# Hybrid decoder layer on eight cores: buffers in the gate weights' space, a sooner second recurrence, an output half by columns, gate and bias matmuls a step later, softmax by blocks, first weights in two pieces

## Chip, cores, metric

One Trainium2 chip, all 8 of its cores, one program on each. The metric is the device time in microseconds of the slowest core, from one launch.

## What is computed

The layer has 512 tokens of 2048 channels, one batch and one layer. Cut to what matters:

```
h = rmsnorm(x, norm_g)
q, k, v, f, z_attn, x_lru, z_lru = split(h @ w_in)         # 8 heads of 128; LRU 1024 channels
log_f = log_sigmoid(f + b_f)
# causal attention per head with the bias cumsum(log_f)[t] - cumsum(log_f)[s]
attn = rmsnorm(softmax(q @ k.T * scale + bias) @ v, attn_norm_g) * silu(z_attn)
u = causal_conv4(x_lru) + conv_b
r, i = sigmoid(block_diag(u, w_rg) + b_rg), sigmoid(block_diag(u, w_ig) + b_ig)
a = exp(-8 * r * softplus(-lam));   g = sqrt(1 - a*a) * i * u
h_t = a_t * h_{t-1} + g_t                                  # the recurrence, a scan over tokens
lru = rmsnorm(h, lru_norm_g) * silu(z_lru)
out = rmsnorm(x + concat(attn, lru) @ w_out, final_norm_g)
```

## The kernel before

Each core owns 64 tokens, 16 in each block of 128. What needs all tokens (the LRU input path, its gates and scan) every core computes in full, channels on partitions, for all 512 tokens; what belongs to a token (q, z, the scores' rows, the output) it computes for its own 64. Keys and values are never formed: the query is multiplied by the key weights (`keys`), turned, and multiplied by x (`scores`); the probabilities are multiplied by x (`weigh`) and the result by the value weights (`values`).

**The stream.** All large inputs are "units" of 128 x 1024 floats, in the order that `stream()` writes down: x 0 to 7 with XA 0 to 7 (input weights of LRU channels 0 to 511) and 12 of 16 Q units between; XB 0 to 7 (channels 512 to 1023) with the rest of Q and ZL 0 to 15; the gate weights gA and gB; KT k with ZA k-1; OL 0 to 13; xn and V; OL 14, 15; OA 0 to 15. SyncE issues their DMAs in this order into slots; `place()` (line 142) gives each unit the slot free longest, and the slots open in steps: 8 (raw_ring), 4 more behind XB 7 (raw_mid), 6 more when all of h has been picked (raw_late, in the space of u, r_gate and i_gate), 8 more when the scores are done (raw_last, in the space of x). A DMA into a used slot waits until its unit was used.

**Precision.** Products over full x are done as three passes of fp32r on a high and a low half: ScalarE writes the high half (`split_hi`), VectorE the low (`lo_part`), TensorE runs lines 417 to 419. Products with the own 64 tokens are fp32, two of 64 columns side by side (`own_step`, line 449; `values`, 692; `out_step`, 703).

**Order of the work.** TensorE's order is written out by hand (lines 460 to 744). ScalarE, POOL and VectorE walk the same stream: at unit n each does `split_hi` or `lo_part` of unit n and then what `after(kind, i)` lists for unit n - 4. Engines meet only through semaphores, and each does its list strictly in order. So what an engine does next depends on the list, and a wait in it holds all that stands behind it.

**The start.** The first x and XA units come in halves of 512 columns; ScalarE and VectorE split them at once (`HEAD`, lines 780 to 786 and 1174 to 1182).

**First recurrence group** (channel blocks 0 to 3, while XB streams): TensorE runs gate(t, 0) and gate(t, 1) in banks 6 and 7, ScalarE their sigmoids (`gate_sigmoid`), POOL i*u (`gate_input`), ScalarE exp and tanh (`decays`), POOL a*a (`square_decay`), VectorE `mult_square`, ScalarE `mult_sqrt`, POOL `drive`, VectorE the scan (`recur`, 1281), POOL `mask_h`. The gate of block 3 stands at the end of step s = 3, the turn of the query rows ahead of the own steps of s = 4, the bias matmul (537, from VectorE's scan neg_c) at s = 6; `keys(0)` waits for ScalarE's copy of that bias. Blocks 4 to 7 go the same way while KT and ZA stream (`gates_b`, `decays` at ZA 6 to 9, scans at ZA 11 and 12, `pick_h` 1287 at ZA 13). VectorE's `norm_x` (1223) of blocks 4 to 7 stands behind the first group's scans and the low half of gB. Bank 6 is used by every turned key: `turn_keys(k)` waits for `qk_lo_part(k - 1)` on VectorE (1311) and for ScalarE's `copy_keys`.

**Softmax** (behind ZA 15): VectorE goes through reading, shifting, capping and row maxima, each for the four blocks of 512, 384, 256 and 128 columns (1424 to 1445), and waits between; ScalarE then does the exponentials; VectorE scales (1452); TensorE turns (663) after eleven OL steps.

**Output.** Each half has 1024 of the 2048 columns. OL and OA units of a half are summed over 8 steps into one bank each. `add_out` (1319) adds the second half in two pieces of 256 of the 512 columns (each row of the bank holds two halves by partition), both when all 8 steps are done; ScalarE squares each; TensorE sums (743); then root, scale, store.

## Time and profile before

| | us |
|---|---|
| median of 3 runs | 314.31 |
| lowest, highest | 314.19, 334.87 |
| the profiled execution's own time | 314.21 |
| its span, slowest core (5) | 312.5 |
| spans of the 8 cores | 309.7 to 312.5 |
| busy on core 5: TensorE, VectorE, ScalarE, POOL | 292.5, 147.1, 139.6, 97.0 |
| moved by DMA | 79.04 MB, mean 253 GB/s |

The span runs from the first to the last instruction of a core. All times in timelines are from the span's start, on core 5 unless said. The numbers L... are lines of the kernel before. A matmul of fp32 is two records. Times in brackets are idle time of the engine just ahead of an instruction, with what ended it.

### The profile page before, as it was taken

The numbers are of one execution on the slowest core, as the hardware profiler recorded it, in microseconds if no ns is written. First come the engines' busy times: TensorE is split into PE (matmuls) and PEld (weight loads), VectorE is DVE, ScalarE is ACT, GpSimd is POOL, SyncE is SP. The second block draws the span as 40 slices with busy tenths as digits, with TensorE's granted clock in tenths as the row PEclk, the third lists the DMA queues.
The fourth block names the chain that finished last, engine by engine and source line by source line (L and its number), as shares of the span: only waits on it lengthen the run. The fifth ranks groups of instructions, "written<-read, shape, count | busy, mean of one in ns | idle before, by whom it ended". The sixth has DMA issues, their size and how long they took to land.

```text
span 312.5 us, 4330 instructions; the slowest of 8 cores (309.7 to 312.5 us)
## 1 busy us (share of the span) xinstructions
PE 292.5 (94%) x1684; PEld 198.4 (64%) x1684; DVE 147.1 (47%) x201; ACT 139.6 (45%) x224; POOL 97.0 (31%) x77
## 2 busy tenths in 40 slices
PE   0699999999999989999999999999899999999991
PEld 0586666654676657666466877777734998998331
DVE  0667533337951911598688304458387332120202
ACT  2846642325207337911664476653436643443002
POOL 5267344400362526697016323186000000000010
PEclk9999999999999999999999999999999999999998
DMA  5999757988298365666799997879799999999932
GB/s 100 341 309 311 299 202 269 296 249 264 69 268 232 93 221 195 201 201 201 214 295 321 352 275 217 273 272 265 209 299 276 357 331 306 300 339 337 340 149 67
DMA packets 23540, 79.04 MB, mean 253 GB/s; under 512 B 2784, under 2 KB 2912, under 8 KB 23520
## 3 DMA queue, kind: packets, MB, share of 16 engines
q1 hardware_dynamic: 22768, 77.34, 77.8%
q10 hardware_dynamic: 752, 1.43, 1.8%
...
## 4 chain that ended last, share of the span: by engine, by line
PE 87%; DVE 6%; DMA 3%; ACT 2%; issue 1%; SPq 0%; ACTq 0%; DVEq 0%
PE bank L417 16%; PE bank L418 14%; PE bank L419 14%; PE bank L449 13%; PE bank L703 6%; PE bank L692 5%; PE bank L559 4%; DMA raw_ring<-in_XA 3%; PE bank L571 3%; PE bank L603 2%; PE bank L605 2%; PE bank L606 2%; PE bank L493 1%; DVE h_own L1287 1%; PE bank L494 1%; DVE u L1281 1%
## 5 line engine op out<-in xcount | busy, mean ns | idle before, releaser
L417 PE MATMUL bank<-xT,w_hl_ring 128*128 128x512 f32 x128 | 52.4, 409 | 10.5 <-DVE w_hl_ring L1182 10.5
L418 PE MATMUL bank<-xT,w_hl_ring 128*128 128x512 f32 x128 | 50.9, 398 | 0.0
L419 PE MATMUL bank<-xT,w_hl_ring 128*128 128x512 f32 x128 | 50.8, 397 | 0.0
L449 PE MATMUL bank<-raw_ring,own_g 128*64 128x512 f32 x164 | 40.1, 601 | 0.0
L417 PEld LDWEIGHTS bank<-xT,w_hl_ring 128*128 128x128 f32 x128 | 24.7, 193 | 23.7 <-DVE w_hl_ring L1182 10.5
L1070 POOL TENSOR_TENSOR u_hl<-u,u_hl 128x512 fp32r<-128x512 f32 x8 | 16.3, 2032 | 63.5 <-ACT u_hl L751 63.5
L1066 POOL TENSOR_TENSOR sq_sum<-sq_sum,sq 128x512 f32<-128x512 f32 x15 | 25.7, 1712 | 29.9 <-ACT sq L751 28.6
L1164 DVE TENSOR_TENSOR w_hl_ring<-raw_ring,w_hl_ring 128x1024 fp32r<-128x1024 f32 x15 | 19.2, 1280 | 27.1 <-ACT w_hl_ring L751 27.1
L419 PEld LDWEIGHTS bank<-xT,w_hl_ring 128*128 128x128 f32 x128 | 24.6, 192 | 5.4
L418 PEld LDWEIGHTS bank<-xT,w_hl_ring 128*128 128x128 f32 x128 | 24.8, 193 | 4.9
L1134 POOL TENSOR_TENSOR y<-y,gain_out 128x512 f32<-128x512 f32 x1 | 1.3, 1272 | 82.4 <-ACT junk L751 82.4
L1311 DVE TENSOR_TENSOR qk_lo<-bank,qk_hi 128x512 fp32r<-128x512 f32 x16 | 11.0, 690 | 29.5 <-ACT qk_hi L751 29.5
L751 ACT ACTIVATE G<-bank,param 128x512 f32<-128x512 f32 x16 | 11.0, 688 | 26.1 <-PE bank L419 26.1
L751 ACT ACTIVATE w_hl_ring<-raw_ring 128x1024 fp32r<-128x1024 f32 (+1 forms) x17 | 17.1, 1003 | 9.7 <-DMA raw_ring<-in_XB 5.1
L417 PE MATMUL bank<-pT_hi,xn_hl_ring 128*128 128x512 f32 (+1 forms) x64 | 21.0, 328 | 0.0
L418 PE MATMUL bank<-pT_lo,xn_hl_ring 128*128 128x512 f32 (+1 forms) x64 | 20.6, 322 | 0.0
L419 PE MATMUL bank<-pT_hi,xn_hl_ring 128*128 128x512 f32 (+1 forms) x64 | 20.6, 322 | 0.0
L449 PEld LDWEIGHTS bank<-raw_ring,own_g 128*64 128x64 f32 x164 | 10.5, 136 | 15.8 <-issue 14.5
L1235 DVE SCALAR_TENSOR_TENSOR u<-decay,param,u 128x512 f32<-128x512 f32 x24 | 19.6, 869 | 0.0
L751 ACT ACTIVATE xT<-raw_ring,param 128x512 fp32r<-128x512 f32 x16 | 10.8, 715 | 16.9 <-DMA raw_ring<-in_x 12.3
L603 PE MATMUL bank<-xT,qk_hi 128*128 128x512 f32 (+2 forms) x48 | 17.5, 365 | 0.0
L1156 DVE SCALAR_TENSOR_TENSOR xT<-raw_ring,param,xT 128x512 fp32r<-128x512 f32 x14 | 9.9, 748 | 15.4 <-ACT xT L751 15.4
...
## 6 DMA issues: line engine op xcount, KB each, us to landing
...
```

The lines of the kernel that those rows point to most:

```text
L417: nc.tensor.matmul(dst, a_hi, b_hi, start=start, stop=False)
L418: nc.tensor.matmul(dst, a_hi, b_lo, start=False, stop=False)
L419: return nc.tensor.matmul(dst, a_lo, b_hi, start=False, stop=stop)
L449: mm = nc.tensor.matmul(bank[rows, b, :], own_g[:, k, :], raw(n)[:, g * S:(g + 1) * S], start=k == 0, stop=k == KC - 1)
L603: nc.tensor.matmul(dst, q1, xT_hi[:, k, 0:n], start=k == 0 and j > 0, stop=False, skip_group_check=True)
L692: mm = nc.tensor.matmul(bank[rows, 2, b * P:(b + 1) * P], G[:, k % 2, h, :], raw(n)[:, h * P:(h + 1) * P], start=k == 0 and b == 0, stop=k ...
L703: mm = nc.tensor.matmul(bank[rows, OUT_BANK[kind][half], :], (mixL if kind == "OL" else mixA)[:, k, :], raw(n)[:, g * S:(g + 1) * S], star ...
L751: return nc.scalar.activation(dst, src, f, **kw)
L1066: nc.gpsimd.tensor_tensor(sq_sum[:], sq_sum[:], sq[:, k % 2, :], ALU.add).then_inc(sq_added, 1)
L1070: nc.gpsimd.tensor_tensor(u_hl[:, 1, :], u[:, t % GROUP, :], u_hl[:, 0, :].bitcast(F32), ALU.subtract).then_inc(u_split, 1)
L1164: ins = nc.vector.tensor_tensor(lo[:, 0:cols], src[:, 0:cols], hi[:, 0:cols].bitcast(F32), ALU.subtract)
L1235: nc.vector.scalar_tensor_tensor(out=u[:, g, :], in0=decay[:, g, 4 - back:4 - back + S], scalar=col(V_CONVW, (CONV_W - 1 - back) * NH + t) ...
```

## The change

1. `HEAD_PARTS`: the first half of XA 0 is loaded and split as 128 and 384 columns; TensorE waits for the second part at its second group of three.
2. gate(3) moves from the end of s = 3 to behind XB 4; the query turn moves behind the own steps of s = 4; the bias matmul from s = 6 to s = 7, there behind XB 7 and ahead of the own steps. ScalarE's query and bias copies move by one unit.
3. `begin_u(7)` moves from KT 0 to KT 1 on ScalarE.
4. `gate_hl` and `u_hl` share a region with three new slots, raw_gates, used from KT 12 on, once all gates are done. Late slots open in pairs: two at the last scan, two at the last mask, two at the last pick.
5. The second group's exponentials, roots, drives, scans, masks and picks come one to three units sooner and are spread.
6. The softmax ahead of the exponentials goes block by block, with semaphores for each block.
7. The second half of OA is not summed in 8 steps of 512 columns but in three passes over all 8 units, of 256, 128 and 128 columns, in banks 1, 2 and 5; each piece is added and squared when its pass is done.

```diff
-PIECES = ((0, slice(0, S)), (1, slice(0, S // 2)), (1, slice(S // 2, S)))
+PIECES = ((0, slice(0, S)), (1, slice(0, 2 * P)), (1, slice(2 * P, 3 * P)), (1, slice(3 * P, S)))
+PIECE_BANK = (1, 2, 5)
...
+HEAD_PARTS = ((slice(0, P), slice(P, S)), (slice(S, UNIT),))
...
-    opens = [(AT["XB", 7] + RAW + 1, AT_MID), (AT["ZA", 13] + AT_LATE + 1, AT_LATE),
-             (AT["ZA", 15] + AT_LAST + 1, AT_LAST)]
-    sizes = {AT_MID: RAW_MID, AT_LATE: RAW_LATE, AT_LAST: RAW_LAST}
+    opens = [(AT["XB", 7] + RAW + 1, AT_MID, RAW_MID), (AT["KT", 6] + AT_GATES, AT_GATES, RAW_GATES),
+             (AT["KT", 13] + AT_LATE, AT_LATE + 4, 2), (AT["KT", 13] + AT_LATE + 2, AT_LATE, 2),
+             (AT["KT", 14] + AT_LATE + 4, AT_LATE + 2, 2), (AT["ZA", 15] + AT_LAST + 1, AT_LAST, RAW_LAST)]
...
-        gate_hl = own("gate_hl", [P, 2, UNIT], F32R)
+        at_gates = region(8 * UNIT + 8 * S)
+        gate_hl = sb("gate_hl", [P, 2, UNIT], at_gates, F32R)
+        u_hl = sb("u_hl", [P, 2, S], at_gates + 8 * UNIT, F32R)
+        raw_gates = sb("raw_gates", [P, RAW_GATES, UNIT], at_gates)
...
-                elif AT_LATE <= SLOT[n] < AT_LAST:
+                elif AT_GATES <= SLOT[n] < AT_LATE:
+                    sp.wait_ge(gates_done, 4 * GROUP)
+                elif AT_LATE <= SLOT[n] < AT_LATE + 2:
+                    sp.wait_ge(h_masked, 2 * GROUP)
+                elif AT_LATE + 2 <= SLOT[n] < AT_LATE + 4:
                     sp.wait_ge(h_picked, 2 * GROUP)
+                elif AT_LATE + 4 <= SLOT[n] < AT_LAST:
+                    sp.wait_ge(h_ready, 2 * GROUP)
                 elif SLOT[n] >= AT_LAST:
                     sp.wait_ge(scores_done, 1)
                 if n in HEAD:
...
-                    sp.dma_start(raw(n)[:, 0:S], args[kind][i][:, 0:S]).then_inc(head_loaded[HEAD.index(n)], 16)
-                    if n == HEAD[1]:
+                    if n == HEAD[0]:
+                        sp.dma_start(raw(n)[:, 0:S], args[kind][i][:, 0:S]).then_inc(head_loaded[0], 16)
+                    else:
+                        sp.dma_start(raw(n)[:, 0:P], args[kind][i][:, 0:P]).then_inc(head_loaded[1], 16)
+                        sp.dma_start(raw(n)[:, P:S], args[kind][i][:, P:S]).then_inc(head_loaded[2], 16)
...
-                    if n in HEAD:
-                        pe.wait_ge(head_lo, 2 * kk + 2)
                     for t in range(GROUP):
+                        if n in HEAD and (t == 0 or kk == 0 and t == 1):
+                            pe.wait_ge(head_lo, 5 if kk else 2 + t)
...
                 if s == 4:
+                    gate(3, 0, 6)
+                    gate(3, 1, 7)
+                if s == 7:
+                    pe.wait_ge(c_ready, 1)
+                    nc.tensor.matmul(bank[:, 6, :], head_of_row[:], neg_c[:], start=True, stop=True
+                                     ).then_inc(bias_done, 1)
+                for kind, i in OWN_B[s]:
+                    own_step(kind, i, 4 if kind == "Q" else 5)
+                if s == 4:
                     pe.wait_ge(q_copied, 1)
                     pe.wait_ge(gate_read, 2 * GROUP)
                     turn(zq, 7, q_turned)
-                for kind, i in OWN_B[s]:
-                    own_step(kind, i, 4 if kind == "Q" else 5)
...
-                if s == 3:
-                    gate(3, 0, 6)
-                    gate(3, 1, 7)
...
-                if s == 6:
-                    pe.wait_ge(c_ready, 1)
-                    nc.tensor.matmul(bank[:, 6, :], head_of_row[:], neg_c[:], start=True, stop=True
-                                     ).then_inc(bias_done, 1)
...
-            for i in range(16):
+            for i in range(NH):
...
-            for piece in range(3):
+            for (_, c), b in zip(PIECES[1:], PIECE_BANK):
+                for k in range(NH):
+                    n = AT["OA", NH + k]
+                    pe.wait_ge(raw_loaded[SLOT[n]], 16 * LOADS[n])
+                    for g, rows in enumerate(ROWS):
+                        mm = nc.tensor.matmul(bank[rows, b, c], mixA[:, k, :],
+                                              raw(n)[:, g * S + c.start:g * S + c.stop], start=k == 0,
+                                              stop=k == NH - 1)
+                mm.then_inc(piece_done, 1)
+            for piece in range(len(PIECES)):
...
                 act.wait_ge(*((head_loaded[0], 16) if kk == 0 else (raw_loaded[SLOT[HEAD[0]]], 16)))
-                activate(xT_hi[:, kk, :], raw(HEAD[0])[:, half], ACT.Copy, scale=col(V_G, kk)).then_inc(head_hi, 1)
-                act.wait_ge(*((head_loaded[1], 16) if kk == 0 else (raw_loaded[SLOT[HEAD[1]]], 16)))
-                activate(unit_hi_lo(HEAD[1])[0][:, half], raw(HEAD[1])[:, half], ACT.Copy).then_inc(head_hi, 1)
+                activate(xT_hi[:, kk, :], raw(HEAD[0])[:, kk * S:(kk + 1) * S], ACT.Copy, scale=col(V_G, kk)
+                         ).then_inc(head_hi, 1)
+                for part in HEAD_PARTS[kk]:
+                    act.wait_ge(*((head_loaded[2 if part.start else 1], 16) if kk == 0
+                                  else (raw_loaded[SLOT[HEAD[1]]], 16)))
+                    activate(unit_hi_lo(HEAD[1])[0][:, part], raw(HEAD[1])[:, part], ACT.Copy).then_inc(head_hi, 1)
...
-                if (kind, i) == ("ZL", 7):
+                if (kind, i) == ("ZL", 8):
...
-                if (kind, i) == ("ZL", 13):
+                if (kind, i) == ("ZL", 14):
...
-                if (kind, i) == ("KT", 0):
-                    begin_u(6)
-                    begin_u(7)
+                if (kind, i) in (("KT", 0), ("KT", 1)):
+                    begin_u(6 + i)
...
-                if kind == "ZA" and 6 <= i < 10:
-                    decays(i - 2)
-                if (kind, i) in (("ZA", 10), ("ZA", 11)):
-                    mult_sqrt(2 * i - 16)
-                    mult_sqrt(2 * i - 15)
+                if (kind, i) in (("ZA", 6), ("ZA", 8)):
+                    decays(GROUP if i == 6 else GROUP + 3)
+                if (kind, i) == ("ZA", 7):
+                    decays(GROUP + 2)
...
+                if (kind, i) == ("ZA", 6):
+                    decays(GROUP + 1)
+                if (kind, i) in (("ZA", 8), ("ZA", 9)):
+                    mult_sqrt(2 * i - 12)
+                    mult_sqrt(2 * i - 11)
...
-                if kind == "ZA" and 6 <= i < 10:
-                    square_decay(i - 2)
+                if (kind, i) == ("ZA", 6):
+                    square_decay(GROUP)
+                    square_decay(GROUP + 1)
+                if (kind, i) in (("ZA", 7), ("ZA", 8)):
+                    square_decay(i - 1)
...
-                if (kind, i) == ("ZA", 12):
-                    for t in range(GROUP, 2 * GROUP):
-                        mask_h(t)
+                    mask_h(2 * i - 16)
+                    mask_h(2 * i - 15)
...
+            def read_scores(j):
+                b, at = score_at[j]
+                n = (j + 1) * P
+                if j == 0:
+                    nc.vector.tensor_copy(row(0), bank[:, b, at:at + P]).then_inc(first_read, 1)
+                    dve.wait_ge(first_read, 1)
+                    step(nc.vector.tensor_tensor(row(0), bank[:, b, at + P:at + 2 * P], row(0), ALU.add))
+                nc.vector.tensor_tensor(row(j), row(0) if j == 0 else bank[:, b, at:at + n], rstd_x[:, 0:n], ALU.mult
+                                        ).then_inc(block_read[j], 1)
+            def shift_scores(j):
+                dve.wait_ge(block_read[j], 1)
+                nc.vector.scalar_tensor_tensor(out=row(j), in0=row(j), scalar=neg_cq[:, j:j + 1],
+                                               in1=bias[:, 0:(j + 1) * P], op0=ALU.subtract, op1=ALU.add
+                                               ).then_inc(block_shifted[j], 1)
+            def cap_scores(j):
+                dve.wait_ge(block_shifted[j], 1)
+                last = row(j)[:, j * P:(j + 1) * P]
+                nc.vector.tensor_tensor(last, last, cap[:], ALU.min).then_inc(block_capped[j], 1)
+            def max_scores(j):
+                dve.wait_ge(block_capped[j], 1)
+                nc.vector.tensor_reduce(neg_max[:, j:j + 1], row(j), AX_X, ALU.max, negate=True).then_inc(maxed, 1)
...
-                dve.wait_ge(*used(("OA", NH * half + NH - 1)))
+                if half:
+                    dve.wait_ge(piece_done, piece)
+                else:
+                    dve.wait_ge(*used(("OA", NH - 1)))
...
+                if (kind, i) == ("ZA", 10):
+                    recur(GROUP + 1)
...
-                if (kind, i) == ("ZA", 13):
-                    for t in range(GROUP, 2 * GROUP):
-                        pick_h(t)
+                    recur(GROUP)
+                if (kind, i) == ("ZA", 10):
+                    recur(GROUP + 2)
+                    recur(GROUP + 3)
+                if (kind, i) in (("ZA", 11), ("ZA", 12)):
+                    pick_h(2 * i - 18)
+                    pick_h(2 * i - 17)
...
+                    read_scores(3)
+                    read_scores(2)
+                    shift_scores(3)
+                    read_scores(1)
+                    cap_scores(3)
+                    shift_scores(2)
+                    max_scores(3)
+                    cap_scores(2)
+                    read_scores(0)
+                    shift_scores(1)
+                    max_scores(2)
+                    cap_scores(1)
+                    shift_scores(0)
+                    max_scores(1)
+                    cap_scores(0)
+                    max_scores(0)
```

What an engine has in a row shows best on ScalarE and VectorE. First ScalarE from the sigmoids of gate 3 (r_gate, i_gate from bank) to the split of the last XB unit, before:

```order
L751 ACTIVATE r_gate<-bank,param 128x512
L751 ACTIVATE i_gate<-bank,param 128x512
L751 ACT_TABLE_LOAD
L751 ACTIVATE decay<-r_gate,neg_s_110 128x512
L751 ACTIVATE r_gate<-r_gate,s_109 128x512
L751 ACTIVATE decay<-r_gate,neg_s_110 128x512
L751 ACTIVATE r_gate<-r_gate,s_109 128x512
L751 ACTIVATE q_all<-bank 128x4x2x64
L751 ACTIVATE decay<-r_gate,neg_s_110 128x512
L751 ACTIVATE r_gate<-r_gate,s_109 128x512
L751 ACTIVATE w_hl_ring<-raw_ring 128x1024
L751 ACTIVATE decay<-r_gate,neg_s_110 128x512
```

and with the change:

```order
L786 ACTIVATE r_gate<-bank,param 128x512
L786 ACTIVATE i_gate<-bank,param 128x512
L786 ACT_TABLE_LOAD
L786 ACTIVATE decay<-r_gate,neg_s_111 128x512
L786 ACTIVATE r_gate<-r_gate,s_110 128x512
L786 ACTIVATE decay<-r_gate,neg_s_111 128x512
L786 ACTIVATE r_gate<-r_gate,s_110 128x512
L786 ACTIVATE decay<-r_gate,neg_s_111 128x512
L786 ACTIVATE r_gate<-r_gate,s_110 128x512
L786 ACTIVATE w_hl_ring<-raw_ring 128x1024
L786 ACTIVATE q_all<-bank 128x4x2x64
L786 ACTIVATE decay<-r_gate,neg_s_111 128x512
```

The query copy (q_all) and the split of XB 6 (w_hl_ring) have changed places, and a third pair of exp and tanh stands ahead of both.

VectorE between the last query-side product (zs_L) and the picks (h_own), second recurrence group; qk_lo are the low halves of turned keys, r_gate the products of `mult_square`, u the scans. Before:

```order
L1275 SCALAR_TENSOR_TENSOR r_gate<-u,r_gate 128x512
L1311 TENSOR_TENSOR qk_lo<-bank,qk_hi 128x512 x2
L1275 SCALAR_TENSOR_TENSOR r_gate<-u,r_gate 128x512 x3
L1311 TENSOR_TENSOR qk_lo<-bank,qk_hi 128x512 x2
L1281 SCALAR_TENSOR_TENSOR u<-decay,i_gate 128x512 x2
L1311 TENSOR_TENSOR qk_lo<-bank,qk_hi 128x512 x2
L1281 SCALAR_TENSOR_TENSOR u<-decay,i_gate 128x512 x2
L1287 TENSOR_REDUCE h_own<-r_gate 128x64 x4
```

and with the change:

```order
L1319 SCALAR_TENSOR_TENSOR r_gate<-u,r_gate 128x512 x2
L1384 TENSOR_TENSOR qk_lo<-bank,qk_hi 128x512 x2
L1319 SCALAR_TENSOR_TENSOR r_gate<-u,r_gate 128x512 x2
L1325 SCALAR_TENSOR_TENSOR u<-decay,i_gate 128x512
L1384 TENSOR_TENSOR qk_lo<-bank,qk_hi 128x512
L1325 SCALAR_TENSOR_TENSOR u<-decay,i_gate 128x512
L1384 TENSOR_TENSOR qk_lo<-bank,qk_hi 128x512
L1325 SCALAR_TENSOR_TENSOR u<-decay,i_gate 128x512 x2
L1331 TENSOR_REDUCE h_own<-r_gate 128x64 x2
L1384 TENSOR_TENSOR qk_lo<-bank,qk_hi 128x512 x2
L1331 TENSOR_REDUCE h_own<-r_gate 128x64 x2
L1384 TENSOR_TENSOR qk_lo<-bank,qk_hi 128x512 x2
```

The scans stand one or two pairs of turned keys sooner and single between their low halves, and the four picks in a row are now two and two.

ScalarE at the first keys (qk_rows are the key copies, u the starts of a convolution, qk_hi the first turned key). Before:

```order
L751 ACTIVATE bias<-bank 128x512
L751 ACTIVATE zq<-bank,rstd_own 128x512
L751 ACTIVATE qk_rows<-bank 128x512
L751 ACTIVATE u<-decay,param 128x512 x2
L751 ACTIVATE qk_rows<-bank 128x512
L751 ACTIVATE qk_hi<-bank 128x512
```

and with the change:

```order
L786 ACTIVATE bias<-bank 128x512
L786 ACTIVATE zq<-bank,rstd_own 128x512
L786 ACTIVATE qk_rows<-bank 128x512
L786 ACTIVATE u<-decay,param 128x512
L786 ACTIVATE qk_rows<-bank 128x512
L786 ACTIVATE u<-decay,param 128x512
L786 ACTIVATE qk_hi<-bank 128x512
```

The last u start has moved behind the second key copy.

## Rows read from the trace of the kernel before

**Rows 1.** Spans of the cores with their mean granted clock.
```profile
core 6: 309.7 us, clock 0.994
```

**Rows 2.** Waits of TensorE on core 5: total us, times, longest us.
```profile
PE bank L417 <- DVE w_hl_ring L1182: 10.5, 1, 10.5
PE bank L417 <- issue: 0.8, 1, 0.8
PE bank L571 <- DVE qk_lo L1311: 0.8, 1, 0.8
PE bank L571 <- ACT qk_rows L751: 0.6, 1, 0.6
PE bank L663 <- DVE probs L1452: 0.5, 1, 0.5
```

**Rows 3.** Timeline of core 5 (last row: core 6): start us, length us, engine, instruction, [idle before].
```profile
8.48 0.75 DVE L1177 SCALAR_TENSOR_TENSOR xT<-raw_ring,param,xT 128x512 fp32r<-128x512 f32 x1 [8.48 <-ACT xT L751]
...
9.13 0.63 ACT L751 ACTIVATE w_hl_ring<-raw_ring 128x512 fp32r<-128x512 f32 x1 [0.79 <-DMA raw_ring<-in_XA]
...
9.79 0.69 DVE L1182 TENSOR_TENSOR w_hl_ring<-raw_ring,w_hl_ring 128x512 fp32r<-128x512 f32 x1 [0.56 <-ACT w_hl_ring L751]
...
8.18 0.80 PE L417 MATMUL bank<-xT,w_hl_ring 128*128 128x512 f32 x1 [8.18 <-DVE w_hl_ring L1182]
```

**Rows 4.** Timeline of POOL and ScalarE around gate 3.
```profile
115.29 1.27 POOL L1070 TENSOR_TENSOR u_hl<-u,u_hl 128x512 fp32r<-128x512 f32 x1 [7.26 <-ACT u_hl L751]
...
117.64 0.69 ACT L751 ACTIVATE r_gate<-bank,param 128x512 f32<-128x512 f32 x1 [1.48 <-PE bank L419]
...
124.22 0.60 ACT L751 ACTIVATE q_all<-bank 128x512 f32<-128x512 f32 x1 [1.32 <-PE bank L456]
```

**Rows 5.** Timeline of VectorE and POOL, first recurrence group.
```profile
134.28 4.47 DVE L1281 TENSOR_TENSOR_SCAN u<-decay,i_gate 128x512 f32<-128x512 f32 x2
...
143.05 2.24 DVE L1160 TENSOR_TENSOR gate_hl<-raw_ring,gate_hl 128x1024 fp32r<-128x1024 f32 x1
146.21 2.73 DVE L1223 TENSOR_TENSOR decay<-bank,rstd_x 128x512 f32<-128x512 f32 x4 [0.93 <-PE bank L419]
...
137.63 8.81 POOL L1094 TENSOR_TENSOR r_gate<-u,own_mask 128x512 f32<-128x512 f32 x4
```

**Rows 6.** Chain of waits at the first keys: start, length, what.
```profile
150.94 0.89 PE bank L559 x8
...
152.34 1.51 ACT u L751 x2
```

**Rows 7.** Timeline of VectorE, second recurrence group.
```profile
212.43 2.71 DVE L1281 TENSOR_TENSOR_SCAN u<-decay,i_gate 128x512 f32<-128x512 f32 x2
215.06 3.86 DVE L1287 TENSOR_REDUCE h_own<-r_gate 128x64 f32<-128x512 f32 x4
```

**Rows 8.** Timeline of VectorE and ScalarE at the softmax.
```profile
231.20 1.67 DVE L1445 TENSOR_REDUCE neg_max<-probs 128x1 f32<-128x512 f32 x4
...
233.73 0.39 ACT L751 ACTIVATE probs<-probs,neg_max 128x128 f32<-128x128 f32 x1
```

**Rows 9.** Chain of waits: two V units; the last fourteen OA units.
```profile
250.42 1.96 PE bank L692 x32
...
292.51 12.19 PE bank L703 x56
```

**Rows 10.** Windows of core 5 (last but one: DMA share); core 2, last weights' issue and landing (core 2).
```profile
180.00:225.00 45.00, 44.20 (x315) 31.68 (x312) 21.00 (x27) 23.85 (x40) 17.25 (x13) 1.00 0.82 249
...
L407 SPq DMA_DIRECT2D raw_late<-in_OA x3: 1040/1370/1376, 282.5 to 285.0; - x3
...
DMA to landing us min/median/max: 17.9/17.9/18.1
```

**Rows 11.** Timeline of VectorE and TensorE behind the last matmul.
```profile
304.73 0.88 DVE L1319 SCALAR_TENSOR_TENSOR y<-bank,rstd_A,y 128x256 f32<-128x256 f32 x2 [6.06 <-PE bank L703]
...
306.41 0.38 PE L743 MATMUL bank<-ms_y,pair 128*128 128x2 f32 x2 [0.22 <-ACT junk L751]
```

93 lines of the change are left out of this document (39 added, 54 removed).

## The prediction

> **What bounds the kernel now.** I read, in this order, the spans of the cores, the waits of TensorE, the timelines around each wait, the chain of waits, and the DMA rows. The profiled execution took 314.21 us, its slowest core's span is 312.5, so 1.7 us lie around the span; the median of the runs shown, 314.31, is 0.1 above it. All sums below are made against 314.21. The reader is to see that TensorE sets the time almost alone: before its first matmul it waits 10.5 us, and between its first and last large matmul it stands still four times, 0.8, 0.8, 0.6 and 0.5 us, 2.7 us together [rows 2]. What comes ahead of the first matmul passes straight to the end: on core 6 the first matmul starts at 8.18 us and the span is 309.7, on core 5 at 10.54 and 312.5, so 2.4 us of later start come with 2.8 us of longer span [rows 1, 3]. Nothing between them absorbs a shift. So an edit is worth what it takes from the start, from one of those four holes or from the tail, and the DMA queue must keep pace with a TensorE that runs earlier: it is 0.82 busy from 180 to 225 us, and on core 2 the last weights are issued at 285.0 and need 17.9 us, so they land at 302.9 [rows 10], about when they are used.
>
> **First weights in two pieces.** On core 5 ScalarE starts the high half of the first weights at 9.13, having waited 0.79 for their landing, VectorE does the low half at 9.79, 0.69 us, and TensorE starts at 10.54 [rows 3]. With 128 columns instead of 512 the ScalarE step is 0.39 rather than 0.63 (an activation of 128 columns, [rows 8]); the VectorE step is about 0.31, an estimate from 0.69 for 512 columns [rows 3] and 0.88 for two of 256 [rows 11]. That gives 9.13 + 0.39 + 0.31 and the same small gaps, 9.9: a gain of 0.6. If the piece also lands earlier by the 192 KB that no longer stand in it (249 GB/s at 0.82 busy [rows 10] is some 300 GB/s for a full queue, so 0.6 us), VectorE is the limit, busy with the low half of x until 9.23 [rows 3], and TensorE starts at 9.6, a gain of 0.9. The other 384 columns must be ready by the second group of three matmuls; the first matmul alone takes 0.80 [rows 3], and ScalarE and VectorE need about 0.5 and 0.55 more, so they are there about 10.6, and TensorE wants them about 11. I take 0.8; the ends are 0.3, should the extra DMA issue or those 384 columns hold it up, and 0.9.
>
> **Gate matmuls, query turn and bias a step later.** The 0.8 us hole is the gate of channel block 3: it stands two own-token steps, 1.8 us, behind gate 2, while its input goes through ScalarE and then POOL, whose part runs from 115.29 to 116.56 [rows 2, 4]. Behind the 24 matmuls of XB 4 it waits for nothing, so 0.8 us go. But its sigmoids move too. ScalarE ran them at 117.64. The turn of the query rows stood behind the same 24 matmuls and was delivered at 124.22 [rows 4]; less the turn (0.5), the hole (0.8) and the six gate matmuls (1.4) that no longer stand ahead, and with the first gate half and its way to ScalarE (0.9; these three are estimates from the 1.0 us between the hole's end and 117.64), the new place is about 122.4, so 4.7 later. Behind them are queued on ScalarE: eight exponentials and tanhs, the split of XB 6, the query copy, four square roots, the split of XB 7. ScalarE's 1.32 us of waiting for the query turn [rows 4] disappears, so this queue ends 3.4 us later. VectorE's scans and the low half of the second gate weights hang on it: two scans 134.28 to 138.75, then on to 143.05 + 2.24 = 145.29, followed by 0.93 us of idleness before the four norms of XB, which waited for TensorE [rows 5]. Now this queue ends at 148.7. TensorE reaches the same point earlier, by the 0.8 and by the bias matmul, which now stands behind XB 7 (about 0.9, as an own-token step, [rows 9]), so VectorE becomes the late one. The cover of 0.93 is gone. From there: first norm 0.68 (2.73 for four), two u starts on ScalarE of 0.75 each (half of 1.51, [rows 6]), the bias copy 0.6 (as the query copy, [rows 4]): keys(0), which waits for that copy, can start at about 151.3. It started at 150.94 [rows 6] and TensorE itself arrives at 150.1. So here the 0.8 turns into a loss of 0.3 to 0.4.
>
> **One u start behind the key copy.** The 0.6 us hole is the first key turn, waiting for a copy that stands behind two u starts, 1.51 us [rows 2, 6]. One of them moves behind it: 0.75 us less on ScalarE, so the hole closes, counted from whenever keys(0) starts. The two together: minus 0.35 plus 0.75 is 0.4. The shift of 3.4 is made of many small steps that may overlap better, so I take 0.6. The ends: 1.4, if VectorE is in time after all, and a loss of 0.9, if nothing of the 4.7 is recovered.
>
> POOL and VectorE slow each other there: VectorE's scans take 2.23 us each beside POOL's masks of 2.2 (8.81 for four), against 1.36 each where POOL is mostly idle [rows 5, 7]. The Trainium skill (GPSIMD Engine Reference, Specifications) says that GpSimd shares its SBUF interface with VectorE and contends with VectorE instructions that have two SBUF inputs. By that rule the slow durations move along with the queue and the edit gains the 0.6 taken; with the durations of an idle POOL the queue would be 3 us shorter and the edit would gain 1.4, which is rival (a).
>
> **Recurrence sooner.** The second 0.8 us hole is the key turn behind VectorE's two scans (2.71) and four picks of h (3.86, until 218.92), which hold the low half of keys 14 [rows 2, 7]. Exponentials, square roots, scans and picks of the second group now come one to three steps sooner and are spread: two picks at step 11, two at step 12. The tightest new place is the second scan, third and fourth scans and two picks (about 6 us) between the low halves of keys 10 and 12, where it fills VectorE's time almost wholly; another is that square roots with their table load now stand ahead of key copies 10 and 11. Nothing more than some tenths should be late: 0.75 gained, ends 0 and 0.8.
>
> **Softmax by blocks.** VectorE's row maxima run 231.20 to 232.87, and the last, 128-column exponential starts at 233.73, because ScalarE has worked through three wider ones since the first maximum [rows 8]. By blocks the wide exponentials start some 2 us sooner, beside VectorE's remaining work, and the narrow one directly behind the last maximum at about 232.9: 0.8 less, of which some tenths may go to the waits inside VectorE. The hole is 0.5 [rows 2]; TensorE can't gain more. I take 0.5, ends 0.1 and 0.5.
>
> **Output half by columns.** The second half of the attention output was 8 steps of 0.87 (14 steps in 12.19), 6.97 us. Now: 8 pairs with 256 columns, 0.435 each if half a step, and 16 with 128 columns. That shape exists: eight such pairs take 1.96, 0.245 each [rows 9]. 3.48 + 3.92 = 7.4, 0.4 dearer (0.9 if the 256-column pairs cost 0.49, twice a narrow one). In return only 128 columns are left behind the last matmul. From 304.73, the add, to 306.41, the last sum, there were 1.68 us [rows 11]; with one add of about 0.31 and one square of 0.39 plus its read-out of 0.2 it is 0.9, 0.8 less. Three ready sums stand before the last on TensorE, so some of it may be lost. Net I take a gain of 0.2, ends a loss of 0.3 and a gain of 0.4.
>
> **Buffers.** Three slots in the gate space and the earlier late slots cost no engine time. Between 180 and 225 us 18% of the DMA time lies idle, 8 us [rows 10]; when the scores are done, V 2 and two xn units (1 MB) are issued that waited for this before, and what stood ahead of them has landed, where before the six late slots opened only with the last pick of h (218.9, [rows 7]), some 7 us ahead of that point. I estimate a lead of 2.4 MB or 7 us. This must pay for a new need: the 256-column pass wants all eight last units in 3.5 us instead of 7.
>
> **The sum.** 0.8 + 0.6 + 0.75 + 0.5 + 0.2 = 2.85, so 314.21 - 2.85 = 311.4 us, 0.9% less. A measurement of this kernel can tell about 2% from no change (below 308.0 or above 320.6); this lies inside.
>
> **Rivals.**
> (a) VectorE's queue in the first group is in time and both holes there close: 1.4 instead of 0.6, with 0.9 at the start, 0.8 for the recurrence, 0.5 for the softmax and 0.4 at the tail: 4.0, or 310.2 us. For it: the scans are much faster without POOL beside them [rows 5, 7]. Against it: POOL's work moves with them.
> (b) The queue moved behind gate 3 decides: keys(0) starts 1.5 us late where I have 0.35, so the two edits together lose 0.8, and the rest stands: 1.45 gained, 312.8 us. For it: cover of only 0.93 against a shift of 3.4 to 4.7 [rows 4, 5].
> (c) Slower than before: the last weights land as late as they do now. The column passes cannot finish the first until the last unit is there; then 0.44 + 3.92 us of matmuls follow. With a landing at 302.9 [rows 10] the last matmul ends at 307.3 instead of 304.7, less 0.8 in the tail: 314.21 + 1.8 = 316.0 us, and all that was gained before it is lost in this wait. It decides from a landing at 301.1 on, where the result is 314.2. Against it: the 7 us of lead counted above.
>
> **How the numbers follow.** Forecast 0.68, (a) 0.17, (b) 0.10, (c) 0.05. The forecast's own ends, which hardly all fall together, give 310.5 to 312.8; with (a), (b) and part of (c), and some tenths below (a), 309.9 to 313.8 leaves out less than 2 in 10. Faster by over 2% needs 6.2 us, more than all holes, start and tail offer: 0.01. Slower by over 2% needs two mishaps on top of (c): 0.02. Within: 0.97.
>
> **What would show it.** First matmul of the slowest core between 9.6 and 9.9; no hole ahead of gate 3, but a new wait of about 1.2 us before keys(0) for the bias copy; no hole at the first key turn, at the last ones and at the turn of the probabilities; last weights landed before 297; piece rows of 0.245 a pair; 0.9 us from last matmul to last sum. The prediction is wrong if a hole of a microsecond appears between 183 and 225 us, or if TensorE waits for weights in the column passes.

## The result and the profile after

The changed kernel takes 310.7 us (310.68 and 310.75 in two executions, the second is the profiled one) against 314.2: the ratio is 0.989, 95% interval 0.985 to 0.993. That is faster by 1.1%, within what I had called no change; forecast were 311.4 us and 0.9%. The medians over six executions of each are 331.0 us (changed) and 329.8 (before); the first lies outside my range of 309.9 to 313.8. In most executions of every kernel here some pairs of cores run at a mean granted clock of 0.94 or less and end 10 us or more later, so all comparisons below use only cores at 0.99 or more ("undisturbed cores"), mostly by their mean span.

By that measure the kernel before has 310.85 us (176 cores' spans), the changed one 307.38 (42): 3.47 less, plus or minus 0.32, if each core's span is taken as one draw. The spans of the profiled execution, first two and slowest core:

```profile
core 0: 308.3 us, clock 0.993
core 1: 306.2 us, clock 0.994
...
core 5: 309.0 us, clock 0.997
```

The waits of TensorE on core 5, the answer to [rows 2]:

```profile
PE bank L441 <- DVE w_hl_ring L1226: 9.9, 1, 9.9
PE bank L441 <- DVE w_hl_ring L1208: 0.8, 1, 0.8
PE bank L584 <- ACT bias L786: 0.8, 1, 0.8
PE bank L596 <- ACT qk_rows L786: 0.2, 1, 0.2
```

All four old holes are gone or nearly so (0.6 at the first key turn is now 0.2). Two new ones stand there: one ahead of the weights XA 2, that nobody had on the list, and the forecast one ahead of the first key matmuls.

The head and the new early hole, timeline of core 5, the answer to [rows 3]:

```profile
9.21 0.31 ACT L786 ACTIVATE w_hl_ring<-raw_ring 128x128 fp32r<-128x128 f32 x1 [1.20 <-DMA raw_ring<-in_XA]
...
9.56 0.29 DVE L1226 TENSOR_TENSOR w_hl_ring<-raw_ring,w_hl_ring 128x128 fp32r<-128x128 f32 x1 [0.65 <-ACT w_hl_ring L786]
...
22.24 1.06 ACT L786 ACTIVATE w_hl_ring<-raw_ring 128x1024 fp32r<-128x1024 f32 x1 [1.40 <-DMA raw_ring<-in_XA]
...
23.33 1.23 DVE L1208 TENSOR_TENSOR w_hl_ring<-raw_ring,w_hl_ring 128x1024 fp32r<-128x1024 f32 x1 [1.05 <-ACT w_hl_ring L786]
```

The first two rows are the 128-column steps, 0.31 and 0.29 us, where 0.39 and 0.31 were estimated. The last two are XA 2: ScalarE waited for its DMA until 22.24, so VectorE's half was ready at 24.6, and TensorE lost 0.9 us. Before the change, on the same core, ScalarE, VectorE and TensorE took XA 2 at these times:

```profile
20.55 1.06 ACT L751 ACTIVATE w_hl_ring<-raw_ring 128x1024 fp32r<-128x1024 f32 x1
...
21.89 1.22 DVE L1164 TENSOR_TENSOR w_hl_ring<-raw_ring,w_hl_ring 128x1024 fp32r<-128x1024 f32 x1
...
25.23 0.50 PE L417 MATMUL bank<-xT,w_hl_ring 128*128 128x512 f32 x1
```

VectorE's half was ready at 23.1, 2.1 us ahead of its use. So two things made the hole here: TensorE comes sooner, and XA 2 comes 1.7 us later (22.24, before 20.55).

The first keys, timeline of ScalarE, VectorE and TensorE, the answer to [rows 5, 6]:

```profile
147.32 2.47 DVE L1267 TENSOR_TENSOR decay<-bank,rstd_x 128x512 f32<-128x512 f32 x4
...
148.03 1.52 ACT L786 ACTIVATE u<-decay,param 128x512 f32<-128x512 f32 x2 [9.74 <-DVE decay L1267]
149.46 0.57 ACT L786 ACTIVATE bias<-bank 128x512 f32<-128x512 f32 x1
...
150.18 1.95 PE L584 MATMUL bank<-raw_ring,q_all 128*64 128x256 f32 x16 [0.78 <-ACT bias L786]
```

VectorE's norms are no longer preceded by idleness: its queue is late. ScalarE idles for 9.74 us, starts two u and only then copies the bias, for which TensorE waits 0.78 us.

The column passes and the tail, timeline of core 5, the answer to [rows 9, 11] (the first row begins the pass of 256 columns, the second the two of 128):

```profile
294.94 1.03 PE L772 MATMUL bank<-raw_last,mixA 128*64 128x256 f32 x8
...
298.39 0.61 PE L772 MATMUL bank<-raw_last,mixA 128*64 128x128 f32 x8
...
301.23 0.83 PE L772 MATMUL bank<-raw_ring,mixA 128*64 128x128 f32 x12
301.98 1.34 PE L778 MATMUL bank<-ms_y,pair 128*128 128x2 f32 x8
302.10 0.35 DVE L1396 SCALAR_TENSOR_TENSOR y<-bank,rstd_A,y 128x128 f32<-128x128 f32 x1 [1.40 <-PE bank L772]
302.49 0.31 ACT L786 ACTIVATE junk<-y 128x128 f32<-128x128 f32 x1 [1.34 <-DVE y L1396]
```

Before the change the last large matmuls ended 0.05 us ahead of the add at 304.73, as now they end 0.05 ahead of the one at 302.10:

```profile
301.93 2.74 PE L703 MATMUL bank<-raw_late,mixA 128*64 128x512 f32 x12
```

And the weights, windows of core 2 (the last but one column is the DMA share), the answer to [rows 10]:

```profile
280.00:290.00 10.00, 10.00 (x76) 5.86 (x77) 1.77 (x4) 2.75 (x6) 0.00 (x0) 1.00 0.73 231
290.00:294.00 4.00, 4.00 (x24) 1.36 (x21) 0.01 (x1) 0.00 (x0) 0.00 (x0) 1.00 0.00 0
```

By 290 us all weights are in on this core. The last packet of the queue ends between 286.8 and 290.7 us on the eight cores; before the change it ended between 297.2 and 302.5.

Where the 3.46 us of core 5's span (312.49 to 309.03) went, with the starts of TensorE's first own-token matmul, first key matmul and so on as marks (the last large matmul by its end):

| stretch | before | after | difference |
|---|---|---|---|
| start to first own-token matmul (first matmul 10.54, now 9.90) | 24.23 | 22.80 | -1.43 |
| to the first key matmul (the early hole, 0.9, lies in it) | 126.54 | 127.38 | +0.84 |
| to the first key turn | 3.62 | 2.96 | -0.66 |
| first to last key turn | 65.63 | 64.65 | -0.98 |
| last score matmul to turn of the probabilities | 10.72 | 10.20 | -0.52 |
| attention sum to the end of the last large matmul | 12.55 | 12.63 | +0.08 |
| from there to the end | 7.81 | 6.98 | -0.83 |

Two of these need a word. Of the first 1.43, 0.64 is the sooner first matmul; the other 0.79 is that TensorE reached its upper clock level 3.9 us behind its first matmul instead of 5.6 (last section), which no edit aimed at. And the last two rows come out otherwise with the start of the last large matmul as the mark, as the expectations of e4 and e11 count: +0.40 and -1.15. The last matmul itself lasts 0.59 us with 512 columns and 0.27 with 128, and these 0.32 go from one row to the other; the sum, -0.75, is the same.

### The profile page after: what moved, and what is told of

It is laid out like the page before. It is cut to its first block, busy times and chain, and to the rows that moved or that the text cites. A ratio compares the mean times of both kernels' runs of the same rounds, so it can differ in the third digit from the quotient of the medians.

```text
span 309.0 us, 4471 instructions; the slowest of 8 cores (306.2 to 309.0 us)
## 1 busy us (share of the span) xinstructions
PE 291.5 (94%) x1750; PEld 201.6 (65%) x1750; DVE 149.8 (48%) x203; ACT 140.5 (45%) x227; POOL 98.5 (32%) x77
## 3 DMA queue, kind: packets, MB, share of 16 engines
q10 hardware_dynamic: 752, 1.43, 1.8%
## 4 chain that ended last, share of the span: by engine, by line
PE 80%; ACT 5%; DMA 5%; DVE 4%; issue 3%; SPq 2%; DVEq 0%; ACTq 0%
PE bank L441 12%; PE bank L443 11%; PE bank L442 11%; PE bank L474 11%; PE bank L728 7%; PE bank L717 5%; DMA raw_ring<-in_XA 5%; PE bank L584 5%; PE bank L628 3%; PE bank L630 3%; PE bank L631 3%; PE bank L596 3%; PE bank L772 2%; ACT r_gate L786 2%; DVE u L1325 2%
## 5 line engine op out<-in xcount | busy, mean ns | idle before, releaser
L474 PE MATMUL bank<-raw_ring,own_g 128*64 128x512 f32 x168 | 41.1, 601 | 0.0
L786 ACT ACTIVATE w_hl_ring<-raw_ring 128x1024 fp32r<-128x1024 f32 (+3 forms) x18 | 17.3, 961 | 12.6 <-DMA raw_ring<-in_XA 6.4
L474 PEld LDWEIGHTS bank<-raw_ring,own_g 128*64 128x64 f32 x168 | 10.8, 136 | 16.5 <-issue 15.1
L442 PE MATMUL bank<-pT_lo,xn_hl_ring 128*128 128x512 f32 (+1 forms) x64 | 20.6, 322 | 0.0
L1200 DVE SCALAR_TENSOR_TENSOR xT<-raw_ring,param,xT 128x512 fp32r<-128x512 f32 x14 | 10.6, 797 | 12.0 <-ACT xT L786 12.0
```

The costliest lines, as they stand in the source:

```text
L442: nc.tensor.matmul(dst, a_hi, b_lo, start=False, stop=False)
L474: mm = nc.tensor.matmul(bank[rows, b, :], own_g[:, k, :], raw(n)[:, g * S:(g + 1) * S], start=k == 0, stop=k == KC - 1)
L786: return nc.scalar.activation(dst, src, f, **kw)
```

## Experiments

Each run stands with the mean span of its undisturbed cores and, with a 95% interval, its distance to the changed kernel's 307.38 where nothing else is said. A stretch is one of the table's. Those between the first own-token matmul and the last large one are the same to 0.1 us on every undisturbed core of a run (the hole of XA 2 and one wait in e5 aside), so they tell more than the span; the last one differs between cores by up to 0.7.

| run | edit of the changed kernel | mean span (cores) | difference |
|---|---|---|---|
| e1_gates_back | gate 3, turn, bias in old places | 307.46 (22) | +0.08 ± 0.46 |
| e2_one_head | first weights in one piece | 307.80 (22) | +0.42 ± 0.55 |
| e3_bias_first | bias copy ahead of u starts | 306.37 (16) | -1.01 ± 0.49 |
| e4_rows_out | output half by rows again | 308.33 (30) | +0.95 ± 0.41 |
| e5_old_slots | slot plan of before | 307.61 (26) | +0.23 ± 0.45 |
| e6_softmax_back | softmax of before | 307.89 (28) | +0.51 ± 0.43 |
| e7_recur_back | second recurrence in old steps | 308.33 (30) | +0.95 ± 0.46 |
| e8_loads_first | x 2, XA 2 ahead of own, Q | 308.21 (8) | +0.83 ± 0.53 |
| e9_loads_bias | e3 and a mended e8 | 305.78 (24) | -1.60 ± 0.55 |
| e10_starts_back | both u starts behind one key copy | 308.12 (24) | +0.74 ± 0.47 |
| e11_columns_only | kernel before, output by columns | 310.05 (24) | -0.80 ± 0.52 to before |
| e12_loads_one_head | e9, first weights in one piece | 306.55 (46) | +0.77 ± 0.60 to e9 |

**e1_gates_back.** Is the step of gate 3, query turn and bias worth anything?

```
                 if s == 4:
-                    gate(3, 0, 6)
-                    gate(3, 1, 7)
...
                 for kind, i in OWN_B[s]:
                     own_step(kind, i, 4 if kind == "Q" else 5)
...
+                if s == 3:
+                    gate(3, 0, 6)
+                    gate(3, 1, 7)
...
-                if (kind, i) == ("ZL", 14):
+                if (kind, i) == ("ZL", 13):
                     act.wait_ge(bias_done, 1)
```

> The changed kernel with the gate matmuls of channel block 3, the query turn, the bias matmul and the two ScalarE copies that follow them back in their old places; all else stays changed. Theory 1 (the step was worth nothing, because it took one hole and made another): the hole of 0.8 us ahead of gate 3 is back, the wait of 0.8 us for the bias copy ahead of the first key matmuls is gone, the stretch from the first own-token matmul to the first key matmul stays within 0.2 us of the changed kernel's, and so does the whole time. Theory 2 (VectorE's queue would be late without the move as well): both holes are there, the stretch and the time are 0.8 us longer. Theory 3 (the move costs more than it gives): the stretch is shorter by 0.3 us or more than in the changed kernel.

Waits of TensorE on core 0, which in the changed kernel has the early hole and the bias wait:

```profile
PE bank L441 <- DVE w_hl_ring L1226: 9.0, 1, 9.0
PE bank L441 <- issue: 0.8, 1, 0.8
```

The hole at gate 3 (named "issue" as before) is back and the wait for the bias is gone. The stretch from the first own-token to the first key matmul is 126.46 us, on the changed kernel's cores without an early hole 126.50. Theory 1: one hole was exchanged for another, to 0.04 us.

**e3_bias_first.** Is it VectorE's lateness, or ScalarE's order, that costs the 0.8?

```
-                if (kind, i) == ("ZL", 14):
+                if (kind, i) == ("XB", 7):
                     act.wait_ge(bias_done, 1)
                     activate(bias[:], bank[:, 6, :], ACT.Copy).then_inc(bias_copied, 1)
-                if (kind, i) == ("XB", 7):
                     begin_u(4)
                     begin_u(5)
```

> The changed kernel with ScalarE's copy of the bias ahead of the two u starts of channel blocks 4 and 5 instead of behind them. Theory 1 (the wait of 0.8 us ahead of the first key matmuls is a matter of order alone: ScalarE idles 9.7 us there with the bias matmul already done some 1.4 us before the last norm): the wait is gone, nothing takes its place, and the first key turn and the end come 0.6 to 0.8 us sooner, about 0.25% of the time. Theory 2 (VectorE's late norms decide whatever the order): the first key matmuls start 0.8 sooner, but the wait comes back at the first key turn, at 0.5 us or more, or at the next ones, and less than 0.3 us is gained at the last key turn.

On core 2, timeline of ScalarE, and all that TensorE waits for:

```profile
146.14 0.60 ACT L786 ACTIVATE bias<-bank 128x512 f32<-128x512 f32 x1 [7.79 <-PE bank L542]
147.44 1.52 ACT L786 ACTIVATE u<-decay,param 128x512 f32<-128x512 f32 x2 [0.70 <-DVE decay L1266]
```

```profile
PE bank L441 <- DVE w_hl_ring L1225: 9.2, 1, 9.2
```

The stretch from the first own-token to the first key matmul is 125.58 us where no early hole lies in it, 0.92 shorter, and the key turns that follow do not give it back (2.98 and 64.62 to 64.67). Theory 1, with a little more than its 0.8. VectorE's norms are late here too (ScalarE still waits for them ahead of the u starts, the 0.70 in the second row), but the key matmuls did not need what is made of them there; they needed a copy that was queued behind it.

**e10_starts_back.** The move of one u start:

```
-                if (kind, i) in (("KT", 0), ("KT", 1)):
-                    begin_u(6 + i)
+                if (kind, i) == ("KT", 0):
+                    begin_u(6)
+                    begin_u(7)
```

> The changed kernel with both u starts (channel blocks 6 and 7) behind the first key copy again. Theory 1: the hole of 0.6 us ahead of the first key turn is back, the stretch from the first key matmul to the first key turn is 3.62 us instead of 2.96, and the mean span of undisturbed cores is 0.65 us longer. Theory 2 (with the bias wait ahead of the keys ScalarE has had time to do it anyway): 0.3 us or less.

The stretch from first key to first key turn is 3.66 us on all eight cores, 0.70 longer. Theory 1. As the gate step comes to nothing (e1), this was all that the two edits gained there.

**e7_recur_back** and **e6_softmax_back.** The old placement in all engines, the core of it on VectorE, and the softmax of before in place of the block functions:

```
-                if (kind, i) == ("ZA", 10):
-                    recur(GROUP + 2)
-                    recur(GROUP + 3)
-                if (kind, i) in (("ZA", 11), ("ZA", 12)):
-                    pick_h(2 * i - 18)
-                    pick_h(2 * i - 17)
+                if (kind, i) == ("ZA", 12):
+                    recur(6)
+                    recur(7)
+                if (kind, i) == ("ZA", 13):
+                    for t in range(GROUP, 2 * GROUP):
+                        pick_h(t)
```

> The changed kernel with the second group of the recurrence (exponentials, square roots, scans, masks, picks) back in its old steps; the late slots wait for the same events. Theory 1: the hole of 0.8 to 1.0 us in the key turns of steps 13 and 14 is back, the stretch from the first to the last key turn is 65.6 us instead of 64.66, and the span is 0.8 to 1.0 us longer. Theory 2 (part of it came from the buffers, which kept the weights ahead in that stretch): the stretch grows by 0.5 us or less. The last weights land within 1 us of the changed kernel's.

```
-                    read_scores(3)
-                    read_scores(2)
-                    shift_scores(3)
...
+                    for j in (3, 2, 1, 0):
+                        nc.vector.tensor_reduce(neg_max[:, j:j + 1], row(j), AX_X, ALU.max, negate=True
+                                                ).then_inc(maxed, 1)
```

> The changed kernel with the softmax of all row blocks in one go per step, as before. Theory 1: the hole ahead of the turn of the probabilities is back, the stretch from the last score matmul to that turn is 0.5 us longer (10.73 instead of 10.20), and so is the span. Theory 2 (the hole has gone because something else comes sooner): the stretch stays at 10.2. Nothing else moves.

A row of TensorE's waits of each, e7 on core 5 and e6 on core 0:

```profile
PE bank L596 <- DVE qk_lo L1377: 0.8, 1, 0.8
```

```profile
PE bank L688 <- DVE probs L1531: 0.5, 1, 0.5
```

The key turns' stretch is 65.61 us instead of 64.66, the way from the last score matmul to the probabilities 10.73 instead of 10.20. Both by theory 1, and the mean spans agree with the stretches.

**e4_rows_out.** The output half by rows:

```
-            for (_, c), b in zip(PIECES[1:], PIECE_BANK):
-                for k in range(NH):
...
+            for i in range(16):
+                out_step("OA", i)
```

> The changed kernel with the second half of the attention output in 8 steps of 512 columns and two pieces of 256 behind the last, as before. Theory 1 (the trace after: column passes cost 0.40 us, the tail is 1.16 us shorter): the stretch from the attention sum to the last large matmul is 0.4 us shorter, the one from there to the end 1.1 to 1.2 us longer, and the time 0.75 us longer, 0.25%. Theory 2 (as predicted: a tail of 0.6 less for 0.4): 0.2 us longer. Nothing before the attention sum moves.

The tail on core 5, timeline:

```profile
301.20 0.88 DVE L1381 SCALAR_TENSOR_TENSOR y<-bank,rstd_A,y 128x256 f32<-128x256 f32 x2 [6.06 <-PE bank L727]
...
302.88 0.38 PE L768 MATMUL bank<-ms_y,pair 128*128 128x2 f32 x2 [0.22 <-ACT junk L776]
```

By the expectation's marks the large matmuls are 0.40 shorter and what follows is 1.19 longer on this core: 0.79 net. Theory 1. By the end of the last large matmul it is 0.08 shorter and 0.87 longer: almost all of it lies behind the matmuls. From the add to the last sum it is again 1.68, both times counted to the first of the sum's two records; in the changed kernel that is 0.84 (302.10 to 302.94).

**e5_old_slots** and **e11_columns_only.** What do the buffers pay for? The first gives the changed kernel the old slot plan, the second gives the kernel before nothing but the columns.

```
-             (AT["KT", 13] + AT_LATE, AT_LATE + 4, 2), (AT["KT", 13] + AT_LATE + 2, AT_LATE, 2),
-             (AT["KT", 14] + AT_LATE + 4, AT_LATE + 2, 2), (AT["ZA", 15] + AT_LAST + 1, AT_LAST, RAW_LAST)]
+             (AT["ZA", 13] + RAW + RAW_MID + 1, AT_LATE, RAW_LATE),
+             (AT["ZA", 15] + RAW + RAW_MID + RAW_LATE + 1, AT_LAST, RAW_LAST)]
```

> The changed kernel with the slot plan of before: no slots in the gate space, all six late slots opened by the last pick of h; the output by columns stays. In the changed kernel the DMA engines have moved all weights by about 288 us, before the change by about 300.5 on core 2. Theory 1 (the buffers pay for the column passes, but not by much, since picks and scores now come 2.5 to 3 us sooner without them too): the last weights land at 296 to 299, TensorE waits 0 to 1.5 us for weights in the first column pass, and the span is longer by that. Theory 2 (rival (c) of the prediction): they land at 300 or later, the wait is 2.5 us or more, and all that the change gained is nearly lost. Theory 3 (the buffers are worth nothing): landing before 296, no wait, span within 0.2 us.

> The kernel before with the output by columns alone: slots, head, gates, starts, recurrence and softmax as before. The tail is 1.16 us shorter and the passes are 0.40 dearer, 0.76 net, if the weights are there. Theory 1 (rival (c) in a small form): the last weights land as in the kernel before, around 298 to 302, the first pass wants the last unit some 8.6 us after the attention sum, at 298.7 to 300.5, so TensorE waits 0 to 2 us there on some cores, and the time is within 0.7 us of before or longer. Theory 2 (the loads have room): no wait above 0.3 us, and the mean span of undisturbed cores is 0.75 us shorter than before. Theory 3 (rival (c) in full): a wait of 2.5 us or more, slower than before by 1.8.

Windows (last but one column: DMA share) of e5 on core 6, then the one row of its timeline with a wait for weights, then the windows of e11 on core 3:

```profile
290.00:295.00 5.00, 5.00 (x32) 2.12 (x30) 0.75 (x1) 0.29 (x1) 0.00 (x0) 1.00 0.73 261
295.00:297.00 2.00, 1.79 (x18) 0.90 (x14) 0.00 (x0) 0.43 (x2) 1.26 (x1) 1.00 0.06 23
```

```profile
297.14 0.65 PE L763 MATMUL bank<-raw_late,mixA 128*64 128x256 f32 x4 [0.35 <-DMA raw_late<-in_OA]
```

```profile
290.00:295.00 5.00, 5.00 (x26) 1.79 (x24) 0.94 (x3) 0.20 (x1) 0.00 (x0) 1.00 0.98 332
295.00:299.00 4.00, 4.00 (x32) 1.94 (x28) 0.75 (x1) 0.61 (x2) 0.00 (x0) 1.00 0.71 289
```

In e5 the last packet ends at 292.1 to 296.7 us, 6.4 later than in the changed kernel in the mean; one core of eight waits, 0.35 us, and its stretch from the attention sum on is 0.57 longer. Theory 3, at the edge of theory 1. In e11 it ends at 293.7 to 299.0 on the six undisturbed cores and none waits, the 0.8 comes in full: theory 2. So rival (c), which needs a landing at 301.1 or later, does not occur even without the buffers. What they are worth at the time of this kernel is 0 to 0.6 us by the stretches; the spans (0.23 ± 0.45) do not tell it from nothing.

**e2_one_head.** The head in one piece:

```
-HEAD_PARTS = ((slice(0, P), slice(P, S)), (slice(S, UNIT),))
+HEAD_PARTS = ((slice(0, S),), (slice(S, UNIT),))
...
-                        if n in HEAD and (t == 0 or kk == 0 and t == 1):
-                            pe.wait_ge(head_lo, 5 if kk else 2 + t)
+                        if n in HEAD and t == 0:
+                            pe.wait_ge(head_lo, 4 if kk else 2)
```

> The changed kernel with the first weights loaded and split in one piece of 512 columns. Theory 1 (the hole of 0.2 to 0.9 us in the weights of step 2 is set by the landing of the loads, so what the head gains is given back there): the first matmul starts 0.6 to 0.8 us later after the first load's issue, the early hole shrinks by the same amount on the cores that have it, and the first own-token matmul and the whole time move by less than 0.3 us. Theory 2 (the hole has to do with the extra DMA issues of the split head): the hole is gone and the first matmul is 0.6 later, the time stays within 0.3 as well, but the weights of step 2 land 0.5 us or more sooner than in the changed kernel. Theory 3 (the head's gain goes to the end): the time is 0.6 us longer or more and the hole stays as it is.

The span grows by 0.42 ± 0.55, which does not tell theory 1 from theory 3, and no trace of it has an undisturbed core. Over all traces of this study the hole of XA 2 (a first stretch to the keys that is over 0.1 us longer) stands on 28 of 54 undisturbed cores with the head in two pieces (0.4 us in the mean of the 54; e8, e9 and e12 not counted) and on 1 of 14 with one piece. So it comes with the split head. Two causes stay possible side by side: TensorE takes XA 2 0.6 us sooner even with the holes (23.0 against 23.6, in the mean), and XA 2 may land later, as theory 2 has it (20.2 against 19.9, a difference of 0.3 ± 0.6). The next runs take away the hole by the order of the loads; they do not tell the two apart.

**e8_loads_first, e9_loads_bias, e12_loads_one_head.** The loads in another order:

```
-        units += [("x", s), ("XA", s)] + [("own", 0)] * (s == 1) + OWN_A[s]
+        units += [("x", s), ("XA", s)] + [("own", 0)] * (s == 2) + OWN_A[s]
...
-OWN_A = shares([("Q", i) for i in range(12)], (0, 1, 1, 1, 2, 2, 2, 3))
+OWN_A = shares([("Q", i) for i in range(12)], (0, 0, 2, 1, 2, 2, 2, 3))
```

> The changed kernel with the loads of x 2 and XA 2 ahead of the own tokens and the first query weights, whose steps on TensorE move behind XA 2 with them. Theory 1 (the early hole is a matter of the loads' order: 1 MB stands ahead of x 2 and XA 2): no undisturbed core has a hole ahead of XA 2, nothing takes its place, and the mean span of undisturbed cores falls by 0.4 to 0.5 us, the mean hole. Theory 2 (all loads of the start together are too late): the hole moves, to XA 2 still, as it now comes 1 us sooner, or to the own-token steps, and the mean span stays within 0.2 us. Theory 3: ScalarE and VectorE, which square and split x, are the late ones: the hole stays at the same size with the loads landed over 2 us ahead.

I had left TensorE's wait for the scaled own tokens in step 1, now ahead of their load's use. On core 1 it shows as this row of TensorE's waits:

```profile
PE bank L441 <- DVE own_g L1240: 1.0, 1, 1.0
```

XA 2 itself was there in time: ScalarE had it at 16.5 us (19.6 on the same core of the changed kernel). The run decides between none of the three theories, and with 8 spans its time says little. The next has the wait in step 2 (`if s == 2: pe.wait_ge(own_gained, 1)`) and the bias copy of e3.

> The changed kernel with two edits that the runs so far point to: the bias copy ahead of the two u starts, and the loads of x 2 and XA 2 ahead of the own tokens and the first query weights, this time with TensorE's wait for the scaled own tokens moved to the step where they are used (in the last try it stood ahead of XA 2 and made the hole of 0.5 to 1.0 us there). Theory 1: no wait before the first keys and no early hole on undisturbed cores; the mean span of undisturbed cores is 0.9 us shorter by the bias and 0.4 to 0.5 by the loads, 1.3 to 1.4 in all, against the changed kernel's 307.4, so 306.0. Theory 2 (VectorE, which works twice as slowly beside POOL there, is late with x 2 and XA 2 even with the loads in time): an early hole of 0.4 us or more stays, and only the 0.9 of the bias is there, 306.4 to 306.5.

Core 5's waits of TensorE are down to the first:

```profile
PE bank L441 <- DVE w_hl_ring L1225: 9.1, 1, 9.1
```

Three of four undisturbed cores have no hole at all, the fourth (core 4) one of 0.2, ahead of XA 1. The span is 305.78: 1.60 ± 0.55 below the changed kernel, 5.07 ± 0.50 (1.6%) below the one before. Theory 1, by the holes; the spans alone give the loads little (e9 against e3: 0.59 ± 0.65 less). This version is ahead of both kernels by these spans, but has no time of its own to set beside 310.7.

> The version with the bias copy first and the loads of x 2 and XA 2 first (305.8 us mean span of undisturbed cores, no early hole), with the first weights in one piece of 512 columns again. In the changed kernel the one piece had cost 0.4 us with an uncertainty of 0.55, since the hole ahead of XA 2 gave time back. Theory 1: with the hole gone the head counts in full: the first matmul is 0.6 to 0.8 us later against the first split, and the mean span of undisturbed cores is 0.6 to 0.8 us longer, 306.4 to 306.6. Theory 2 (what the head gains is lost in the first steps by something that shows no hole, such as the slower pace of the first matmuls): the span stays within 0.3 us of 305.8.

One piece costs 0.77 ± 0.60 us here: theory 1, with the interval just clear of nothing. Even with one piece this version is 0.84 ± 0.46 below the changed kernel; its best execution took 310.14 us.

## Why the prediction was right or wrong

**The step that failed.** It is the sentence "Nothing between them absorbs a shift": the head's 0.8 us were passed whole to the end, and only about 0.5 arrived. The term that was mis-sized most is the output by columns, 0.2 forecast and 0.75 measured. And the median over all six executions, 331.0, lies outside the range: the sum starts from 314.21 and puts at nothing what had raised one of the three times of before to 334.87.

**The sum.** 2.85 us were forecast. 3.46 came in the profiled executions, 3.47 ± 0.32 over all cores. Behind the head the stretches gave 0.70 for gates and starts (0.6 forecast), 0.98 for the recurrence (0.75), 0.52 for the softmax (0.5), 0.75 for the output (0.2): 2.95 against 2.05. About 0.5 remains for the head (0.8), with the uncertainty of the 3.47.

**Head: the first matmul as forecast on core 5, its way to the end wrong.** 9.90 on the slowest core, inside the 9.6 to 9.9 forecast. In part that is luck: the eight cores' first matmuls lie 3 us apart, and in the mean they came 1.5 us sooner (9.50, now 8.04), more than my upper end of 0.9. The claim that nothing absorbs a shift was read from cores 5 and 6 of a kernel in which VectorE had XA 2 ready 0.8 to 2.3 us ahead of its use on all eight cores. The head start uses up this cover. In the changed kernel TensorE takes XA 2 within 0.25 us of VectorE's last write on seven of the eight cores, and 0.9 us go back on core 5. The claim should have been tested with the supply: VectorE's and ScalarE's rows for that load are in the trace of before. With the loads reordered the head is worth 0.77 ± 0.60 (e12); that holds the 0.8 and tells little more.

**Gate, turn and bias: the exchange right, a little large in size, and its remedy missed.** I forecast an exchange of the 0.8 hole for a new wait ahead of the first keys, 1.2 us, through VectorE's queue. It was 0.78. Counted from the first own-token matmul and less the early hole, gate 3's sigmoids came 4.5 us later (117.64, now 121.61; 4.7 forecast), but the norms only 1.7 (146.21, now 147.32; 2.5 forecast): the waits on the way absorbed more than I allowed for. e1 shows the exchange, even to 0.04, instead of the loss of 0.35. What I did not see is that VectorE's lateness needed ScalarE's order to reach TensorE: e3 removes the wait by order alone. With it gates and starts are worth 1.6, about the 1.4 of rival (a), but not by its reason, a VectorE in time.

**u starts.** 0.75 forecast, 0.66 in the trace, 0.70 in e10.

**Recurrence.** 0.98, and 0.95 in e7, where I took 0.75 and 0.8 as the upper end. The hole in TensorE's waits is 0.8, and 0.15 more come with it. The rows suggest why: idle time is counted from the end of the matmul before, and a row lasts 0.39 us where the next start follows after 0.23, so a hole costs up to 0.16 more than the wait list shows. The bias wait is alike, 0.78 in the list and 0.92 by e3. I took the wait list for all of it.

**Softmax.** 0.52 against 0.5, the hole that was there to gain.

**Output by columns: the term that was mis-sized.** I had the passes 0.4 dearer; they are 0.08 dearer. The pass of 256 columns took 3.45 us (3.48 forecast), but the 16 pairs of 128 took 3.5 and not 3.92: 0.22 a pair, where I had taken 0.245 from the value products. The tail gained 0.83, as the 0.8 of the sum has it (from the add to the last sum 0.84 instead of 1.68), but I took off 0.2 for what may be lost, and nothing was. So the net is 0.75, above the 0.4 of my upper end.

**Buffers.** The lead was put at 7 us. The last packet came 10.6 sooner in the mean, 6.4 of it by the slots (e5), the rest with TensorE's and the picks' earlier times. Rivals (b) and (c) did not occur. For (c) I had a landing of 302.9 as typical; it was that of the latest core (302.5 by its packets), the mean is 299.3, and e11 shows the passes fed even then.

So the forecast of 311.4 stands within 0.7 us of 310.7, but partly by luck: a head taken 0.3 too high and parts behind it taken 0.9 too low balanced.
